# Sample attention of a decode step: cached inverse rms fetched in the head, rotated keys fetched by whole sequences

## The chip, the cores and the metric

One NeuronCore of a Trainium2 chip runs the whole program. The metric is the device time of one execution in microseconds. The kernel before took 4427.2 us (median of three runs, 4423.87 to 4427.71).

The engines are called as the profile calls them: PE is TensorE's matmul and PEld its weight load, DVE is VectorE, ACT is ScalarE, POOL is GpSimd, SP is SyncE. SP, ACT and POOL also issue DMAs.

## What is computed

One layer of a decoder trunk on 512 prompt tokens and on 8 sample sequences of 8 tokens each. A sample sequence attends to 2048 cached tokens, which lie in 16 pages of 128 tokens; a page table says which. Three things are cached of a token: a latent of 256 numbers, a rotated key of 64 and, for each of 8 heads, the inverse rms of the key. The part of the reference that the change touches:

```python
lat_p = lat_pool[page_table].reshape(B, past, MLA_KV_RANK)
kr_p = kr_pool[page_table].reshape(B, past, MLA_ROPE)
ir_p = ir_pool[page_table].reshape(B, past, MLA_HEADS)
def scores(lat, krr, ir):
    s = jnp.einsum("bthr,bsr->bhts", q_lat, lat) + jnp.einsum("bthd,bsd->bhts", q_rope, krr)
    return s.astype(F32) * jnp.transpose(ir, (0, 2, 1))[:, :, None, :].astype(F32) * MLA_SCALE
p = jax.nn.softmax(s_all, -1).astype(c.dtype)
o_lat = jnp.einsum("bhts,bsr->bthr", p[..., :past], lat_p) + jnp.einsum("bhts,bsr->bthr", p[..., past:], c)
```

The order in which the cached tokens of a sequence are taken doesn't change the result, as long as the three things are taken in one order. Beside the attention the layer has a gated linear attention, an output projection, an expert layer (for every token and each of 8 heads, 16 rows of `peer_u` and 16 rows of `peer_v`, chosen by scores) and a gated embedding.

## The kernel before, in words

**Tiles.** The tokens are five tiles: four of 128 prompt tokens and one of the 64 sample tokens. The mixers (both attentions and the output projection) run in three groups of tiles, `GROUPS = [[0], [1, 2], [3, 4]]`; the sample tile is in the last one.

**The stream of expert rows.** The expert layer is 36 units of 16 rows on each of two sides, 1152 gathers of 128 x 8 KB. POOL issues each one as an indirect DMA into a ring of 8 buffers (line 2420), in the order of `GATHERS`: 16 of `peer_u`, 16 of `peer_v`, in turn. A gather waits until the row 8 places ahead of it has been used. DVE uses each with one instruction: a dot product for `peer_u` (line 1871), a multiply and add into `total` for `peer_v` (line 1896).

**The weave.** DVE's other work, the mixers of groups 1 and 2 and the routing, is a list of 705 steps between the rows. `ROWS_BEFORE` says for each step how many rows are used before it. DVE executes in this order: a step that has to wait holds up the rows behind it. `STEPS_BEFORE` does the same for ACT, and `PAGES_BEFORE` says ahead of which gather POOL issues each page transfer. In the first group `CHAIN_BEFORE_PIECE` and `CHAIN_BEFORE_COPY` place pieces of the next group's input projection on PE and ACT. All these tables are numbers written out by hand or by a planner.

**The sample attention.** A sequence b has two halves, u = 2b and 2b + 1, of 8 pages each. For each u POOL issues three indirect DMAs (line 2402): latents (128 pieces of 8 KB), rotated keys (128 of 2 KB) and inverse rms (128 of 256 bytes). There are five page buffers; from u = 5 on POOL first waits for `olat_psum`, the end of PE's `weighted` of the sequence that last used the buffer, and u = 3 waits for the prepared `w_uk` (`sprep_psum`), whose bytes lie in buffers 3 and 4. The first transfer waits for the end of the prompt attention.

PE's program (lines 963 to 1073): `w_uk` is transposed and applied to the queries (lines 972, 983); then for each quarter n of a sequence `turn(n + 1)` (transposes, lines 1000 and 1001, behind the wait for the pages), `score(n)` (1012 to 1014), and one of `softmax_max` (1027), `spread_max` (1031), `weighted` (1040 to 1044), `turn_weighted` (1052) of the sequence before. ACT evacuates each turn (2242 to 2244) and takes the exponentials (2251). DVE's steps of a sequence: `scaled` twice (1515, the product with the inverse rms), `top_rows` (1522 to 1528), `top_all` (1533 to 1538), `normed` (1544, 1545). The tile `smask` (line 1524) is loaded with the constants at the start; SP loads `w_uk` (line 621) once the prompt attention has ended.

**The head.** SP issues the page table, the constants and the first rows of x. DVE works out from the page table which cache row each partition fetches (lines 1839 to 1843) and signals `page_rows_ready`. POOL waits for that and then for the end of the first input projection (line 2443).

Of the kernel before, what the change touches and what calls it, by code (L numbers as in the profile page):

```python
# [27 lines left out]
P = 128  # L28
# [14 lines left out]
PAGE_BUFS = 5  # L43
H_MLA, NOPE, ROPE, DV = 8, 128, 64, 128
# [53 lines left out]
CHAIN_BEFORE_COPY = [  # L98
    4, 7, 17, 26, 34, 39, 44, 47, 53, 61, 83, 90, 103, 108, 150, 150, 150]
# [35 lines left out]
for _u in range(UNITS):  # L135
# [40 lines left out]
STEPS_BEFORE = [  # L176
    0, 16, 29, 64, 74, 100, 108, 119, 138, 138, 154, 161, 187, 217, 240, 267, 284, 296, 299, 311, 322, 326, 330, 330,
    330, 330, 330, 345, 345, 345, 345, 345, 345, 345, 363, 364]


def constants():
# [36 lines left out]
    c["in_page"] = (i % 16).astype(np.float32)[:, None]  # L218
    c["which_page"] = (i[:, None] // 16 == np.arange(HALF)[None, :]).astype(np.float32)
# [4 lines left out]
def build(nc, a, o, c):  # L224

    ctx = ExitStack()
    with ctx:
# [17 lines left out]
        tab = sb("tab", [P, NLEV * P + DEC_B * NS + 2 * T * ROPE + 2 * P + NS + DEC_B])  # L245
# [8 lines left out]
        lev, smask = table(NLEV, P), table(DEC_B, NS)  # L254
# [4 lines left out]
        page_ids = sb("page_ids", [P, 2 * DEC_B * HALF], I32)  # L259
        page_rows = sb("page_rows", [P, 2 * DEC_B], U32)  # L260
        in_page = sb("in_page", [P, 1])
        which_page = ring[:, 1, 0:HALF]
        page_f = ring[:, 2, 0:2 * DEC_B * HALF].rearrange("p (u q) -> p u q", q=HALF)
        page_at = ring[:, 3, 0:2 * DEC_B]
# [108 lines left out]
        for _ in range(PAGE_BUFS):  # L373
            pages_sb.append((carve(HALF, KVR), carve(HALF, ROPE), carve(HALF, H_MLA)))
# [4 lines left out]
        unit = HALF * (KVR + ROPE + H_MLA)  # L379
# [126 lines left out]
        def _(e):  # L506
# [1989 lines left out]
```

## Time and profile before

| | |
|---|---|
| median of three runs | 4427.2 us |
| the profiled execution, its time | 4432.46 us |
| the profiled execution, its span | 4430.7 us |
| DVE busy | 3288.9 us (74%) |
| PE busy | 2274.9 us (51%) |
| POOL busy | 2182.4 us (49%) |
| ACT busy | 516.6 us (12%) |
| DMA engines, bytes moved | 1599.50 MB, mean 361 GB/s |

The span runs from the first to the last instruction. Times in rows are from the start of the span. A busy share is an average over stages with different limits, so each stage is read by itself: the stretches of busy time, then who waited for whom in that stretch, then the instructions in the order of time. In a line of waits the first name is the one that waited. In a timeline a bracket at the end gives the engine's idle time ahead of the instruction and what ended it.

### The profile page before, as it was taken

Reading aid. Unit: us, or ns where it says so; the run is one execution under the profiler, and the core shown is the slowest. Engines: PE = TensorE matmul, PEld = TensorE weight load, DVE = VectorE, ACT = ScalarE, POOL = GpSimd, SP = SyncE. Lnnn points to the kernel's source line nnn. Section 1 sums busy time; section 2 is a strip of 40 time slices with the busy share of each in tenths; the row PEclk is TensorE's granted clock in tenths of the full one; section 3 lists DMA queues with packets and bytes.
Section 4 is the critical chain, followed back from the end, with each engine's and each line's share of the span. In section 5 each row is a group of like instructions: output and inputs, shape, how many; then the busy total and the mean of one; then the engine's idle time right before and its main releaser. Section 6 shows DMA issues by size and latency. Waiting matters only on the chain.

```text
span 4430.7 us, 24002 instructions
## 1 busy us (share of the span) xinstructions
PE 2274.9 (51%) x8206; PEld 1357.4 (31%) x8206; DVE 3288.9 (74%) x3698; ACT 516.6 (12%) x1093; POOL 2182.4 (49%) x1232
## 2 busy tenths in 40 slices
PE   8999715424989482678882339720000570000916
PEld 4457403222475131366662213620000230000402
DVE  0130699898566988866889875699999879988682
ACT  2120102122012001211111110100000100001000
POOL 0000365644231546566775563435668547877370
PEclk9999856556999796767665559865555785555957
DMA  8667889988996999979898999998899999999995
GB/s 285 245 234 273 322 351 351 381 360 322 420 388 269 410 414 411 360 284 361 317 379 355 370 367 421 419 366 332 353 399 405 404 422 423 422 403 421 422 418 184
DMA packets 261537, 1599.50 MB, mean 361 GB/s; under 512 B 28019, under 2 KB 49715, under 8 KB 92134
## 3 DMA queue, kind: packets, MB, share of 16 engines
q0 software_dynamic: 176448, 1268.30, 70.8%
q1 hardware_dynamic: 83078, 320.63, 19.2%
q10 hardware_dynamic: 1888, 9.03, 0.5%
q8 instruction: 65, 1.06, 0.1%
q14 instruction: 58, 0.48, 0.0%
HBM read 1554.75 MB, written 42.56 MB: 361 GB/s over the span
## 4 chain that ended last, share of the span: by engine, by line
PE 33%; DVE 27%; DMA 15%; POOL 14%; issue 7%; ACT 2%; SPq 1%; another core or an unknown queue 0%; DVEq 0%; ACTq 0%; POOLq 0%
PE bank L796 15%; POOL ring L2420 13%; DVE total L1896 9%; DVE ring L1871 8%; DMA ring<-in_peer_v,idx_all 5%; PE bank L1208 4%; PE bank L1171 4%; DMA ring<-in_peer_u,idx_all 4%; DMA front<-z_dram 1%; PE bank L770 1%; PE bank L850 1%; POOL front L2402 1%; PE bank L1040 1%; DMA front<-in_cache_k_inv_rms,page_rows 1%; PE bank L1014 1%
## 5 line engine op out<-in xcount | busy, mean ns | idle before, releaser
L1896 DVE SCALAR_TENSOR_TENSOR total<-ring,gate_all,total 128x2048 f32<-128x2048 f32 x571 | 1342.0, 2350 | 190.9 <-DMA ring<-in_peer_v,idx_all 166.4
L2420 POOL DMA_INDIRECT ring<-in_peer_u,idx_all x576 | 1062.8, 1845 | 822.6 <-DVE dots L1871 352.8
L1871 DVE CUSTOM_DVE_ANT_0 ring<-ring,xrow 128x2048 f32<-128x2048 f32 x576 | 1298.2, 2286 | 205.3 <-DMA ring<-in_peer_u,idx_all 202.5
L2420 POOL DMA_INDIRECT ring<-in_peer_v,idx_all x576 | 1003.0, 1741 | 746.4 <-DVE total L1896 327.6
L796 PE MATMUL bank<-front 128*128 128x512 f32 (+3 forms) x2048 | 896.1, 595 | 77.2 <-ACT front L2009 71.8
L770 PE MATMUL bank<-inv_diag,front 128*128 128x128 f32 (+1 forms) x336 | 66.3, 382 | 1286.7 <-DVE inv_diag L1294 1218.7
L796 PEld LDWEIGHTS bank<-front 128*128 128x128 f32 (+1 forms) x2048 | 356.6, 178 | 605.7 <-issue 600.6
L770 PEld LDWEIGHTS bank<-inv_diag,front 128*128 128x128 f32 (+1 forms) x336 | 63.0, 290 | 1292.3 <-DVE inv_diag L1294 1214.2
L1171 PE MATMUL bank<-front 128*128 128x128 f32 (+2 forms) x1536 | 256.7, 329 | 19.1 <-DMA front<-in_peer_w_q 17.4
L1171 PEld LDWEIGHTS bank<-front 128*128 128x128 f32 x1536 | 239.5, 192 | 37.8 <-DMA front<-in_peer_w_q 20.3
L2443 POOL DMA_DIRECT2D ring<-in_w_in x12 | 10.8, 902 | 366.4 <-PE bank L1208 239.2
L1292 DVE RECIPROCAL st<-st 128x1 f32<-128x1 f32 (+1 forms) x20 | 3.2, 161 | 219.2 <-ACT st L1961 219.2
L1208 PE MATMUL bank<-ring 128*128 128x490 f32 x384 | 163.8, 574 | 2.1 <-ACT front L2009 2.1
L2364 ACT ACTIVATE dots<-dots 128x16 f32<-128x16 f32 x36 | 7.7, 215 | 997.9 <-DVE dots L1871 954.1
L834 PE MATMUL bank<-ident,front 128*128 128x128 f32 (+1 forms) x20 | 4.6, 380 | 184.8 <-DVE front L1342 93.1
L1000 PE MATMUL bank<-ident,front 128*128 128x128 f32 x256 | 75.5, 397 | 40.6 <-DMA front<-in_cache_k_inv_rms,page_rows 34.8
L1208 PEld LDWEIGHTS bank<-ring 128*128 128x128 f32 x384 | 70.4, 190 | 74.9 <-issue 71.8
L2380 POOL DMA_DIRECT2D xrow<-xn_dram x6 | 3.4, 576 | 179.1 <-DMA z_dram<-total 102.5
L1116 PE MATMUL bank<-front 128*128 128x128 f32 (+1 forms) x288 | 42.7, 321 | 90.8 <-DVE front L1605 79.6
L1487 DVE MAX8 front<-front 128x8 f32<-128x128 f32 (+1 forms) x80 | 19.2, 280 | 91.7 <-ACT front L2219 91.1
L1331 DVE TENSOR_TENSOR g_mla<-g_mla 128x128 f32<-128x128 f32 x1 | 0.3, 291 | 100.5 <-DMA g_mla<-in_qk_gain_q 100.5
L1040 PE MATMUL bank<-front 128*64 128x256 f32 x256 | 69.7, 440 | 7.9 <-ACT front L2251 7.9
(306 smaller groups left out, 2889.4 us busy)
## 6 DMA issues: line engine op xcount, KB each, us to landing
front<-in_w_in SPq DMA_DIRECT2D x64, 980.0 KB, 6.9
front<-in_w_out SPq DMA_DIRECT2D x48, 1024.0 KB, 9.1
front<-in_peer_w_q SPq DMA_DIRECT2D x48, 1024.0 KB, 13.5
front<-in_w_ple_gate SPq DMA_DIRECT2D x48, 1024.0 KB, 9.0
ring<-in_w_in POOLq DMA_DIRECT2D x12, 1960.0 KB, 10.1
front<-in_w_uq SPq DMA_DIRECT2D x6, 1536.0 KB
ring<-in_peer_u,idx_all POOLq DMA_INDIRECT x576
ring<-in_peer_v,idx_all POOLq DMA_INDIRECT x576
```

The lines of the kernel that those rows point to most:

```text
L770: mm = e.matmul(out, row, inv_diag[:R, :R], start=True, stop=True)
L796: mm = e.matmul(bank[4 * sl + c][:R, 0:ncol], XT[:, k, sl * P:sl * P + R], W[:, n % SLABS, c * ncol:(c + 1) * ncol], start=(k == 0), stop= ...
L850: mm = e.matmul(bank[j][:R, 0:2 * QK], cqT[:, slot(t), k, 0:R], wq[:, k, j * 2 * QK:(j + 1) * 2 * QK], start=(k == 0), stop=(k == 3))
L1000: e.transpose(bank[k][:, j * P:(j + 1) * P], latb[:, i, k * P:(k + 1) * P], ident[:, :])
L1014: mm = e.matmul(S, lt[0:ROPE, 2, j * P:(j + 1) * P], qrT[0:ROPE, b, :], start=False, stop=True)
L1040: e.matmul(bank[7][0:NS, 0:KVR], pTs[:, pg, :], latb[:, pg % HALF, :], start=(pg == 0), stop=False)
L1171: mm = e.matmul(bank[j][:, 0:ntok], W[:, n % SLABS, at:at + P], XT[:, k, 0:ntok], start=(k == 0), stop=(k == KD - 1))
L1208: mm = e.matmul(bank[6 + sl][:, 0:IN_BANK], xt[:, k, sl * P:(sl + 1) * P], chunk(n)[:, k % 8, :], start=(k == 0), stop=(k == KD - 1))
L1871: e.tensor_tensor_reduce(out=ring[:, b, :], in0=ring[:, b, :], in1=xrow[:, t % 2, :], scale=1.0, scalar=0.0, op0=ALU.mult, op1=ALU.add, ac ...
L1896: e.scalar_tensor_tensor(out=total, in0=ring[:, b, :], scalar=c1, in1=total, op0=ALU.mult, op1=ALU.add).then_inc(s("summed"), 1)
L2402: e.indirect_dma_start(out=dst.rearrange("p i d -> p (i d)"), out_offset=None, in_=a[pool][0].rearrange("n (r i) d -> (n r) (i d)", r=16), ...
L2420: e.indirect_dma_start(out=ring[:, k % RING, :], out_offset=None, in_=a[("peer_u", "peer_v")[side]][0], in_offset=bass.IndirectOffsetOnAxi ...
```

## The change

- **Inverse rms**: eight transfers, one for a sequence (128 pieces of 512 bytes), issued by POOL in the head right after `page_rows_ready`, into a tile of its own, `page_irms`. DVE waits for them once, ahead of the first `scaled`.
- **Rotated keys**: one transfer for a sequence (128 pieces of 4 KB) into three buffers `kr_sb`, ahead of the latents of its first half; from the fourth sequence on it waits for the last `turn` of the sequence that used the buffer.
- **Latents**: as before, one transfer for a half. The token order changes: a partition holds 16 tokens of a page, of which a half has 8.
- So POOL issues 24 transfers in the attention (8 of keys, 16 of latents) where it issued 48.
- `smask` leaves the constants: SP loads it ahead of `w_uk`, and PE's preparation waits for both. `page_ids` moves into the ring. DVE has two more small instructions in the head.
- All five tables are new. On PE three entries move by one step each within the first group; entries past the end of the chain have no effect. On DVE the 705 steps stay and stand at other rows.

The entries of the tables for the sample attention, by half u and sequence b:

| | before | after |
|---|---|---|
| first `scaled`, rows used | 395 | 397 |
| `normed` of b = 0 to 7, rows used | 409, 420, 435, 448, 462, 476, 490, 500 | 406, 419, 432, 445, 458, 471, 486, 496 |
| end of the sample steps, rows used | 508 | 504 |
| pages of u = 0 to 4, ahead of gather | 390, 396, 396, 399, 399 | 389, 390, 391, 397, 402 |
| pages of u = 5 to 10 | 415, 419, 431, 431, 442, 447 | 414, 415, 424, 424, 437, 442 |
| pages of u = 11 to 15 | 453, 463, 469, 469, 480 | 449, 458, 464, 464, 476 |

```diff
+KR_BUFS = 3
-PAGES_BEFORE = [390, 396, 396, 399, 399, 415, 419, 431, 431, 442, 447, 453, 463, 469, 469, 480]
+PAGES_BEFORE = [389, 390, 391, 397, 402, 414, 415, 424, 424, 437, 442, 449, 458, 464, 464, 476]
...
+        page_irms = sb("page_irms", [P, DEC_B, N_PAGES * H_MLA])
...
+        def pages_landed(u):
+            return 16 * sum(2 - v % 2 for v in range(u % PAGE_BUFS, u + 1, PAGE_BUFS))
...
-            e.dma_start(smask[:, :, :].rearrange("p a b -> p (a b)"), c["smask"]).then_inc(s("consts_loaded"), 16)
...
+                    e.dma_start(smask.rearrange("p a b -> p (a b)"), c["smask"]).then_inc(s("sample_w_loaded"), 16)
                     e.dma_start(wuk_f, a["w_uk"][0].rearrange("(k p) h d -> p k (h d)", p=P)).then_inc(s("sample_w_loaded"), 16)
...
-                        e.wait_ge(s(f"pages_landed{u % PAGE_BUFS}"), 16 * 3 * (u // PAGE_BUFS + 1))
+                        e.wait_ge(s(f"pages_landed{u % PAGE_BUFS}"), pages_landed(u))
...
-                    ir = pages_sb[(2 * b + half) % PAGE_BUFS][2].rearrange("p g h -> p (g h)")
+                    if b == 0 and half == 0:
+                        e.wait_ge(s("page_irms_loaded"), 16 * DEC_B)
+                    ir = page_irms[:, b, half * HALF * H_MLA:(half + 1) * HALF * H_MLA]
...
+            def pages(dst, pool, tokens, at):
+                return e.indirect_dma_start(out=dst, out_offset=None,
+                                            in_=a[pool][0].rearrange("n (r i) d -> (n r) (i d)", i=tokens),
+                                            in_offset=bass.IndirectOffsetOnAxis(ap=page_rows[:, at:at + 1], axis=0))
...
-                    for dst, pool in zip(pages_sb[u % PAGE_BUFS], ("cache_kv_latent", "cache_k_rope", "cache_k_inv_rms")):
-                        e.indirect_dma_start(out=dst.rearrange("p i d -> p (i d)"), out_offset=None,
...
+                    b = u // 2
+                    if u % 2 == 0:
+                        if b >= KR_BUFS:
+                            e.wait_ge(s("latT_psum"), 4 * (b - KR_BUFS) + 4)
+                        pages(kr_sb[b % KR_BUFS].rearrange("p i d -> p (i d)"), "cache_k_rope", 2 * HALF, b)\
                             .then_inc(s(f"pages_landed{u % PAGE_BUFS}"), 16)
+                    pages(pages_sb[u % PAGE_BUFS].rearrange("p i d -> p (i d)"), "cache_kv_latent", HALF, DEC_B + u)\
+                        .then_inc(s(f"pages_landed{u % PAGE_BUFS}"), 16)
...
             e.wait_ge(s("page_rows_ready"), 1)
+            for b in range(DEC_B):
+                pages(page_irms[:, b, :], "cache_k_inv_rms", 2 * HALF, b).then_inc(s("page_irms_loaded"), 16)
```

## Rows read from the trace of the kernel before

**Rows 1.** Busy time by stretch; a count follows each engine, then PE clock, DMA share.
```profile
core 0: us, PE busy (x) PEld busy (x) DVE busy (x) ACT busy (x) POOL busy (x), PEclk, DMA share, GB/s
1957.00:2330.00 373.00, 312.08 (x1648) 251.25 (x1646) 291.83 (x245) 61.91 (x115) 273.87 (x140) 0.69 0.85 335
...
2900.00:3450.00 550.00, 9.84 (x79) 9.18 (x77) 535.04 (x733) 12.41 (x28) 339.12 (x191) 0.51 0.92 371
3450.00:4340.00 890.00, 273.25 (x712) 132.39 (x712) 734.86 (x509) 45.68 (x111) 564.84 (x301) 0.66 1.00 412
```

**Rows 2.** Waits of DVE, 1957 to 2330: total us, times, longest us.
```profile
DVE ring L1871 <- DMA ring<-in_peer_u,idx_all: 21.2, 3, 12.2
DVE front L1538 <- PE bank L1031: 16.2, 2, 12.3
DVE ms L1533 <- PE bank L1027: 9.3, 4, 6.0
DVE ms L1544 <- PE bank L1044: 8.8, 4, 4.5
DVE front L1515 <- PE bank L1014: 6.2, 3, 2.3
DVE front L1515 <- remote: 6.0, 1, 6.0
DVE total L1896 <- DMA ring<-in_peer_v,idx_all: 5.7, 3, 3.7
DVE front L1538 <- issue: 2.2, 1, 2.2
```

**Rows 3.** Waits of PE in the same stretch, and two of its six (timeline).
```profile
PE bank L1000 <- DMA front<-in_cache_k_inv_rms,page_rows: 34.8, 6, 12.1
...
2014.31 0.69 PE L1000 MATMUL bank<-ident,front 128*128 128x128 f32 x2 [12.13 <-DMA front<-in_cache_k_inv_rms,page_rows]
...
2215.45 0.69 PE L1000 MATMUL bank<-ident,front 128*128 128x128 f32 x2 [9.60 <-DMA front<-in_cache_k_inv_rms,page_rows]
```

**Rows 4.** POOL's page transfers, 1880 to 2330: count | busy us, mean ns | idle before.
```profile
L2402 POOL DMA_INDIRECT front<-in_cache_k_rope,page_rows x16 | 38.8, 2422 | 4.9 <-issue 4.9
L2402 POOL DMA_INDIRECT front<-in_cache_k_inv_rms,page_rows x16 | 34.9, 2180 | 4.9 <-issue 4.9
L2402 POOL DMA_INDIRECT front<-in_cache_kv_latent,page_rows x16 | 22.7, 1422 | 13.9 <-PE bank L1044 8.9 <-issue 5.0
```

**Rows 5.** Timeline of POOL: five of its issues.
```profile
2000.81 0.94 POOL L2402 DMA_INDIRECT front<-in_cache_kv_latent,page_rows  x1 [0.30 <-issue]
...
2003.31 9.13 POOL L2402 DMA_INDIRECT front<-in_cache_k_inv_rms,page_rows  x1 [0.30 <-issue]
...
2066.19 2.08 POOL L2402 DMA_INDIRECT front<-in_cache_kv_latent,page_rows  x1 [0.30 <-issue]
...
2207.11 6.80 POOL L2402 DMA_INDIRECT front<-in_cache_k_inv_rms,page_rows  x1 [0.30 <-issue]
...
2245.84 0.94 POOL L2402 DMA_INDIRECT front<-in_cache_kv_latent,page_rows  x1 [8.94 <-PE bank L1044]
```

**Rows 6.** Busy time by 10 us; columns as in rows 1.
```profile
1980.00:1990.00 10.00, 10.00 (x71) 6.92 (x70) 10.00 (x12) 0.00 (x0) 9.70 (x2) 0.93 0.29 105
...
2000.00:2010.00 10.00, 2.17 (x13) 1.65 (x13) 7.75 (x9) 0.00 (x0) 9.09 (x4) 0.60 1.00 422
```

**Rows 7.** Timeline of DVE and PE at the start of the sample attention.
```profile
1891.66 26.23 DVE L1896 SCALAR_TENSOR_TENSOR total<-ring,gate_all,total 128x2048 f32<-128x2048 f32 x11
...
1899.78 1.11 PE L972 MATMUL bank<-ident,front 128*128 128x128 f32 x4 [14.68 <-DMA front<-in_w_uk]
...
1941.73 0.69 DVE L1515 TENSOR_TENSOR front<-bank,front 128x512 f32<-128x512 f32 x1 [23.84 <-remote]
```

**Rows 8.** Timeline of the head, and POOL's wait there.
```profile
6.89 0.43 SPq L539 DMA_DIRECT2D tab<-const_smask  x1
...
16.28 1.91 ACT L1960 ACTIVATE front<-front 128x2048 f32<-128x2048 f32 x1 [2.61 <-DMA front<-in_x_prompt]
...
POOL ring L2443 <- PE bank L796: 127.3, 1, 127.3
```

More of the change, by code:

```diff
@@ L92 @@
 CHAIN_BEFORE_PIECE = [
[1 row of a table removed]
[1 row of a table added]
     36, 38, 40, 41, 41, 41, 41, 41, 41, 41, 41, 41, 44, 44, 44, 45, 45, 45, 45, 45, 45, 45, 45, 45, 48, 51, 52, 52,
     56, 56, 56, 56, 56, 56, 56, 56, 56, 56, 56, 56, 56, 58, 78, 78, 78, 78, 78, 80, 83, 100, 116, 132, 148, 149,
[2 rows of a table removed]
[2 rows of a table added]
 CHAIN_BEFORE_COPY = [
-    4, 7, 17, 26, 34, 39, 44, 47, 53, 61, 83, 90, 103, 108, 150, 150, 150]
+    6, 9, 19, 28, 34, 40, 44, 47, 48, 55, 67, 69, 77, 101, 124, 128, 133]
 PASSES = {}
@@ L139 @@
 GATHERS.append((UNITS - 1, 1))
-PAGES_BEFORE = [390, 396, 396, 399, 399, 415, 419, 431, 431, 442, 447, 453, 463, 469, 469, 480]
+PAGES_BEFORE = [389, 390, 391, 397, 402, 414, 415, 424, 424, 437, 442, 449, 458, 464, 464, 476]
 ROWS_BEFORE = [
[30 rows of a table removed]
[30 rows of a table added]
 STEPS_BEFORE = [
-    0, 16, 29, 64, 74, 100, 108, 119, 138, 138, 154, 161, 187, 217, 240, 267, 284, 296, 299, 311, 322, 326, 330, 330,
-    330, 330, 330, 345, 345, 345, 345, 345, 345, 345, 363, 364]
+    0, 9, 30, 70, 80, 94, 110, 119, 138, 142, 142, 167, 187, 227, 245, 266, 283, 297, 298, 319, 321, 325, 330, 330, 330,
+    330, 332, 345, 345, 345, 345, 345, 345, 345, 363, 387]
 def constants():
@@ L217, in constants @@
     c["sin"] = np.concatenate([-sin, sin], -1).astype(np.float32)
-    c["in_page"] = (i % 16).astype(np.float32)[:, None]
-    c["which_page"] = (i[:, None] // 16 == np.arange(HALF)[None, :]).astype(np.float32)
+    c["in_page"] = (i % HALF).astype(np.float32)[:, None]
+    c["which_page"] = (i[:, None] // HALF == np.arange(N_PAGES)[None, :]).astype(np.float32)
     c["iota16"] = np.tile(np.arange(TOPK, dtype=np.float32), (P, 1))
@@ L244, in build @@
         ident = sb("ident", [P, P])
-        tab = sb("tab", [P, NLEV * P + DEC_B * NS + 2 * T * ROPE + 2 * P + NS + DEC_B])
+        tab = sb("tab", [P, NLEV * P + 2 * T * ROPE + 2 * P + NS + DEC_B])
         tab_used = [0]
@@ L252, in table @@
             return ap.rearrange("p (a b) -> p a b", b=shape[1]) if len(shape) == 2 else ap
-        lev, smask = table(NLEV, P), table(DEC_B, NS)
+        lev = table(NLEV, P)
         cosT, sinT = table(T, ROPE), table(T, ROPE)
@@ L258, in build @@
         iota16 = sb("iota16", [P, TOPK])
-        page_ids = sb("page_ids", [P, 2 * DEC_B * HALF], I32)
-        page_rows = sb("page_rows", [P, 2 * DEC_B], U32)
+        page_ids = ring[:, 4, 0:DEC_B * N_PAGES].bitcast(I32)
+        page_rows = sb("page_rows", [P, 3 * DEC_B], U32)
+        page_irms = sb("page_irms", [P, DEC_B, N_PAGES * H_MLA])
         in_page = sb("in_page", [P, 1])
-        which_page = ring[:, 1, 0:HALF]
-        page_f = ring[:, 2, 0:2 * DEC_B * HALF].rearrange("p (u q) -> p u q", q=HALF)
-        page_at = ring[:, 3, 0:2 * DEC_B]
+        which_page = ring[:, 1, 0:N_PAGES]
+        page_f = ring[:, 2, 0:DEC_B * N_PAGES].rearrange("p (u q) -> p u q", q=N_PAGES)
+        page_at = ring[:, 3, 0:3 * DEC_B]
         eps = sb("eps", [P, 1])
@@ L373, in build @@
         for _ in range(PAGE_BUFS):
-            pages_sb.append((carve(HALF, KVR), carve(HALF, ROPE), carve(HALF, H_MLA)))
+            pages_sb.append(carve(HALF, KVR))
+        smask = carve(DEC_B, NS)
+        kr_sb = [carve(N_PAGES, ROPE) for _ in range(KR_BUFS)]
         pTs = carve(N_PAGES + 1, NS)
@@ L378, in build @@
         olr, smax, sdiag, ones = carve(KVR), carve(NS), carve(NS), carve(P)
-        unit = HALF * (KVR + ROPE + H_MLA)
+        unit = HALF * KVR
         wuk_f, w_ukT = carve(KVR // P, H_MLA * NOPE, at=half0 + 3 * unit), carve(H_MLA, KVR)
@@ L530, in query_slabs @@
                                 .rearrange("(k p) n -> p k n", p=P)).then_inc(s(f"w_landed{n % SLABS}"), 16)
-            e.dma_start(page_ids[:, :], a["page_table"].rearrange("b n -> (b n)").partition_broadcast(P)).then_inc(s("page_ids_loaded"), 16)
+            e.dma_start(page_ids, a["page_table"].rearrange("b n -> (b n)").partition_broadcast(P)).then_inc(s("page_ids_loaded"), 16)
             e.dma_start(which_page, c["which_page"]).then_inc(s("page_ids_loaded"), 16)
@@ L964, in sample_attention @@
             def sample_attention():
-                e.wait_ge(s("sample_w_loaded"), 16)
+                e.wait_ge(s("sample_w_loaded"), 32)
                 for h in range(H_MLA):
@@ L991, in turn @@
                     u = n // 2
-                    latb, krb, _ = pages_sb[u % PAGE_BUFS]
+                    latb, krb = pages_sb[u % PAGE_BUFS], kr_sb[u // 2 % KR_BUFS]
                     if n % 2 == 0:
-                        e.wait_ge(s(f"pages_landed{u % PAGE_BUFS}"), 16 * 3 * (u // PAGE_BUFS + 1))
+                        e.wait_ge(s(f"pages_landed{u % PAGE_BUFS}"), pages_landed(u))
                     if n:
@@ L1000, in turn @@
                             e.transpose(bank[k][:, j * P:(j + 1) * P], latb[:, i, k * P:(k + 1) * P], ident[:, :])
-                        mm = e.transpose(bank[2][0:ROPE, j * P:(j + 1) * P], krb[:, i, :], ident[:, :])
+                        mm = e.transpose(bank[2][0:ROPE, j * P:(j + 1) * P], krb[:, u % 2 * HALF + i, :], ident[:, :])
                     mm.then_inc(s("latT_psum"), 1)
@@ L1038, in weighted @@
                     for pg in range(N_PAGES):
-                        latb = pages_sb[(2 * b + pg // HALF) % PAGE_BUFS][0]
+                        latb = pages_sb[(2 * b + pg // HALF) % PAGE_BUFS]
                         e.matmul(bank[7][0:NS, 0:KVR], pTs[:, pg, :], latb[:, pg % HALF, :], start=(pg == 0), stop=False)
@@ L1066, in sample_attention @@
                     part(DEC_B - 1)
-                e.wait_ge(s("sample_w_loaded"), 32)
+                e.wait_ge(s("sample_w_loaded"), 48)
                 e.wait_ge(s("olatT_sb"), DEC_B)
@@ L1183, in queries @@
                         mm.then_inc(s("key_scores"), 1)
-            e.wait_ge(s("consts_loaded"), 16 * 14)
+            e.wait_ge(s("consts_loaded"), 16 * 13)
             for side in range(2):
@@ L1836, in _ @@
             e.memset(eps[:, :], EPS).then_inc(s("fills_ready"), 1)
-            e.wait_ge(s("consts_loaded"), 16 * 14)
+            e.wait_ge(s("consts_loaded"), 16 * 13)
             e.wait_ge(s("page_ids_loaded"), 32)
-            link(e.tensor_copy(page_f, page_ids[:, :].rearrange("p (u q) -> p u q", q=HALF)))
-            link(e.tensor_tensor(page_f, page_f, which_page.unsqueeze(1).to_broadcast([P, 2 * DEC_B, HALF]), ALU.mult))
-            link(e.tensor_reduce(page_at, page_f, AX, ALU.add))
-            link(e.tensor_scalar(page_at, page_at, 16.0, in_page[:, :], ALU.mult, ALU.add))
+            link(e.tensor_copy(page_f, page_ids.rearrange("p (u q) -> p u q", q=N_PAGES)))
+            link(e.tensor_tensor(page_f, page_f, which_page.unsqueeze(1).to_broadcast([P, DEC_B, N_PAGES]), ALU.mult))
+            link(e.tensor_reduce(page_at[:, 0:DEC_B], page_f, AX, ALU.add))
+            link(e.tensor_scalar(page_at[:, 0:DEC_B], page_at[:, 0:DEC_B], float(HALF), in_page[:, :], ALU.mult, ALU.add))
+            halves_at = page_at[:, DEC_B:3 * DEC_B].rearrange("p (u h) -> p u h", h=2)
+            mark(e.tensor_scalar(halves_at[:, :, 0], page_at[:, 0:DEC_B], 2.0, None, ALU.mult))
+            link(e.tensor_scalar(halves_at[:, :, 1], page_at[:, 0:DEC_B], 2.0, 1.0, ALU.mult, ALU.add))
             e.tensor_copy(page_rows[:, :], page_at).then_inc(s("page_rows_ready"), 1)
@@ L2390, in pages_until @@
                     if u == 0:
-                        e.wait_ge(s("page_rows_ready"), 1)
                         e.wait_ge(s("pv_done"), HH * len(PHALVES))
```

2 lines of the change are left out of this document (removed), and 64 rows, old and new, of tables (CHAIN_BEFORE_PIECE, ROWS_BEFORE).

## The prediction

> **What bounds the kernel now.** I read the stretches of busy time first. From 2900 us to 3450 us DVE is busy for 535 of 550 us, so there the row instructions themselves set the pace; from 3450 us to 4340 us the DMA share is 1.00, so there the bytes of the gathers and weights do [rows 1]. In neither stretch does the sample attention run. What happens in it reaches the end only as a shift: it comes later or earlier to these two stretches, which then take the same rows and bytes in the same time.
>
> The sample attention lies between 1890 and 2330 us. In its main stretch, 1957 to 2330 us, no resource is full: PE 312 of 373 us, DVE 292, POOL 274, DMA share 0.85 [rows 1]. DVE has 373 - 292 = 81 us without work, and that is what can be won, because DVE executes rows and attention steps in one fixed order. Next I read who ended these waits. PE steps of the attention ended 48.7 us (the six lines that name PE, "remote" or issue: 16.2 + 9.3 + 8.8 + 6.2 + 6.0 + 2.2), late gathers 26.9 us (21.2 + 5.7) [rows 2]. Then PE: it idles 373.0 - 312.1 = 60.9 us there, and for 34.8 us of it, six times, it stands ahead of `turn` because pages have not landed [rows 3]. The named transfer is always the inverse rms, which is simply the last of the three issued. Last POOL: the 48 page transfers took 38.8 + 34.9 + 22.7 = 96.4 us of it, 2.01 us each, and 0.30 us of issue between two [rows 4]. One issue takes 0.94 us when DVE is idle, 2.08 us beside running rows, and up to 9.13 us in a run of dot products [rows 5].
>
> **The change, part by part.**
>
> *Page transfers in the loop.* From u = 5 on, 33 transfers become 16 (11 of latents, 5 of keys). At 2.01 + 0.30 us each, 17 fewer are 39 us of POOL's time. POOL is not what ends last in this stretch, so the gain has to be followed to the two waits. An odd u now needs one issue, not three. Of PE's six waits, the first (12.13 us) has POOL's 9.13 us issue in it, but also a full DMA queue: the share is 0.29 from 1980 to 1990 us and 1.00 from 2000 to 2010 us [rows 3, 5, 6]. The latents still stand behind the gathers issued just before. One gather fewer is ahead of them in the new table (414 for 415): 1.05 MB at 422 GB/s [rows 6], 2.5 us. I take 2.5 of the 12.1. The other five waits, 34.8 - 12.1 = 22.7 us, I take as gone. The last of them, 9.60 us, had a third issue of 6.80 us that now doesn't exist [rows 3, 5], and the new table places the pages of u = 7 to 15 four to seven gathers earlier. So PE loses 25.2 of its 60.9 us of idle time. DVE's waits for PE should shrink in that proportion: 48.7 x 25.2 / 60.9 = 20.2 us. Bounds: 0, if other PE waits take their place, and 27.8 us (48.7 x 34.8 / 60.9), if all six go.
>
> *Late gathers.* The 26.9 us of [rows 2] come where POOL is held by page issues. Half the issues, half the waits: -13.4 us. Against it stands a new wait of POOL. A page of gather slot n is reached once row n - 9 is used. Compared with the row ahead of which `normed` stands, which marks the end of the `weighted` that POOL must wait for, the pages of u = 7, 9, 11, 13, 15 were reached 2 rows after and 2, 4, 2, 5 rows before; now 4, 4, 5, 3 and 4 rows before. POOL would then block at `olat_psum` with the gathers queued behind it, and DVE waits for those. It blocked once so far, 8.94 us [rows 5]. The price of one such block is at most the 5.7 us that DVE waited for `peer_v` rows [rows 2]. I take two new ones, +11.4 us. The part sums to -2.0 us; bounds -26.9 (no late gather, no block) and +9 (four new blocks).
>
> *Start of the attention.* DVE stands 23.84 us ahead of the first `scaled` [rows 7]. That step moves from row 395 to 397, and a row takes 26.23 / 11 = 2.38 us [rows 7], so two rows now fill 4.8 us of it. `smask` on SP ahead of `w_uk` costs 0.43 us of issue [rows 8] and 0.26 MB at 422 GB/s, 0.6 us, while PE waits for `w_uk` [rows 7]: +1.0. Pages of u = 1 come some five gathers earlier, but the chain from `w_uk` on ends later than they do, so nothing for that. Sum -3.8 us; bounds -4.8 and 0.
>
> *Head.* Eight issues of 0.94 + 0.30 us are 9.9 us of POOL, inside a wait of 127.3 us [rows 8]; they cost nothing unless that wait were under 10 us. DVE's two added instructions lie in its wait for the first rms. The DMA queue gets 0.52 MB more and 0.26 MB less, +0.6 us at 422 GB/s, while x, which lands at 16.28 us, starts one issue and 0.26 MB earlier, -1.0 us [rows 8]. I take 0; bounds -1 and +2.
>
> *Other tables.* They reorder the same work. DVE's 705 steps stay, PE's shift by single steps. The trace of before cannot show what that gives; I take 0, with 0.2% (9 us) either way.
>
> *Sum.* -20.2 - 2.0 - 3.8 + 0 + 0 = -26.0 us. DMA idles 0.15 x 373 = 56 us in this stretch [rows 1], so it can deliver the same bytes in 26 us less. The profiled execution took 4432.5 us, 5.3 us above the median of the runs. So 4406.5 profiled, and 4401 us as a median.
>
> **The rivals.**
>
> *Given back at POOL.* POOL issues fast only while DVE idles: 0.94 against 2.08 us [rows 5]. If DVE's 20 us of idle time go, some 16 issues (20 / 1.24) become slow, 16 x 1.14 = 18 us of POOL, against 39 us that it saves. That speaks against a full return. For it speak the issues of 6 to 9 us, which come in dot products without an idle DVE; if three more of them come, the gathers are late by what the chain gained. Then about 4424 us, within 0.2% of now. The Trainium skill, page "SBUF — State Buffer", section "SBUF: two separate sides", says that VectorE and GpSimd share a port pair as an exclusive lock, held for a whole instruction, so that descriptors issued from GpSimd starve. The 2.08 us beside a row agrees with it; the 9.13 us is several rows long, more than one instruction's hold. By that rule taken to its end, a busier DVE always pays in later gathers, which is this rival.
>
> *Slower: POOL blocked too early.* The mechanism is the new wait above, now at all five odd pages. The ring holds 8 rows, 8 x 2.38 = 19.0 us. Take off a page issue and a gather issue (2.08 each) and the gather's transfer (2.5): 12.3 us. A block longer than that is lost one for one. If PE's chain stays as late as now, blocks of 20 us cost 7.7 us each, 38.5 in all, against 24 won: 4427 + 14.5 = 4441 us. Against it: the one block in the trace lasted 8.94 us, under that point.
>
> *All of it goes.* 27.8 + 26.9 + 3.8 = 58.5 us: 4369 us. It needs every late gather to vanish, though they occur in other stages too, without pages.
>
> *Not what it says.* Should the page transfers between 1890 and 2330 us not number 24, or the other eight not lie ahead of 127 us, the sum is void; I see nothing for it.
>
> **How the numbers follow.** The forecast (4387 to 4416) has 0.52, all of it 0.12, given back 0.20, blocked 0.16. A measurement of this kernel can tell about 0.2% (9 us) from no change. Faster by more: 0.52 + 0.12 = 0.64; within: 0.20; slower by more: 0.16. The range goes from 4369 to 4442: it leaves out about 0.06 below and 0.09 above.
>
> **What would show it.** PE's waits ahead of line 1000 fall from 34.8 us to about 10. The waits of DVE for PE fall to about 29 us in a stretch about 25 us shorter. POOL's page issues there number 24 and sum to about 50 us. POOL's waits for line 1044 rise from one to about three, each under 12 us. If DVE's waits for gathers rise above 27 us instead, one of the first two rivals holds: the second if POOL waits for line 1044, the first if its issues of over 4 us multiply. If DVE's idle time in the attention falls by 26 us and the total doesn't, the tables elsewhere took it. The head should reach its first weights at the same time within 2 us.

## The result and the profile after

The changed kernel takes 4365.4 us (median of four runs, 4364.24 to 4371.93) against 4426.4 us for the kernel before in the same runs (four, 4423.87 to 4427.71). The ratio is 0.9866, 95% interval 0.9849 to 0.9883: 59 us less, 52 to 67. The prediction was 4401 us, with a range from 4369 to 4442. The time lies below it, 4 us under the rival "All of it goes" (4369).

The profiled execution took 4364.66 us with a span of 4362.9 us. Line 1000 is now 1009, 1515 is 1526, 1871 and 1896 (the rows) are 1885 and 1910, 2402 (the pages) is 2399. Busy time by stretch, columns as in [rows 1]; the first row is the main stretch of the sample attention:

```profile
core 0: us, PE busy (x) PEld busy (x) DVE busy (x) ACT busy (x) POOL busy (x), PEclk, DMA share, GB/s
1945.00:2262.00 317.00, 283.53 (x1579) 227.32 (x1578) 273.33 (x231) 57.83 (x108) 246.36 (x116) 0.74 0.92 372
...
2840.00:3390.00 550.00, 36.63 (x220) 32.43 (x220) 533.54 (x739) 30.05 (x71) 314.86 (x187) 0.54 0.92 371
3390.00:4270.00 880.00, 257.52 (x637) 119.61 (x635) 727.91 (x496) 29.14 (x69) 575.88 (x303) 0.65 1.01 416
```

The main stretch is 317 us long for 373, and DVE has 317 - 273 = 44 us without work in it for 81. Behind it nothing is different in kind: one stretch that DVE fills, one that the DMA queue fills. What the attention wins is kept, as the prediction said. The waits of DVE in the main stretch, total us, times, longest:

```profile
DVE ms L1555 <- PE bank L1053: 12.2, 4, 5.0
DVE front L1526 <- PE bank L1023: 9.3, 3, 5.3
DVE ms L1544 <- PE bank L1036: 7.1, 5, 3.1
DVE total L1910 <- DMA ring<-in_peer_v,idx_all: 5.9, 6, 2.0
DVE ring L1885 <- DMA ring<-in_peer_u,idx_all: 5.6, 5, 2.8
DVE front L1549 <- PE bank L1040: 2.9, 2, 1.7
```

Waits for PE are 31.5 us for 48.7, waits for gathers 11.5 us for 26.9 [rows 2]. PE's wait ahead of `turn`, and POOL's page transfers from 1840 to 2330 us (groups as in [rows 4], then POOL's wait for a free buffer):

```profile
PE bank L1009 <- DMA front<-in_cache_kv_latent,page_rows: 2.5, 2, 1.4
...
L2399 POOL DMA_INDIRECT front<-in_cache_kv_latent,page_rows x16 | 29.2, 1827 | 19.7 <-PE bank L1053 16.1 <-issue 3.7
L2399 POOL DMA_INDIRECT front<-in_cache_k_rope,page_rows x8 | 15.9, 1982 | 2.7 <-issue 2.7
...
POOL front L2399 <- PE bank L1053: 16.1, 4, 6.4
```

PE waits 2.5 us for pages, where it waited 34.8 [rows 3]. The 24 transfers take 45.1 us of POOL, and POOL is blocked four times. The start of the attention, and the first rows of x in the head:

```profile
1883.86 1.11 PE L981 MATMUL bank<-ident,front 128*128 128x128 f32 x4 [14.78 <-DMA front<-in_w_uk]
...
1917.12 0.69 DVE L1526 TENSOR_TENSOR front<-bank,page_irms 128x512 f32<-128x512 f32 x1 [1.97 <-PE bank L1023]
...
1930.47 0.69 DVE L1526 TENSOR_TENSOR front<-bank,page_irms 128x512 f32<-128x512 f32 x1 [12.66 <-PE bank L1023]
...
13.43 1.91 ACT L1974 ACTIVATE front<-front 128x2048 f32<-128x2048 f32 x1 [0.41 <-DMA front<-in_x_prompt]
```

x is there 2.85 us earlier than in [rows 8], and DVE's first row instruction starts at 486.8 us for 488.5.

**Where the 68 us of the two profiled spans lie** is seen by counting row instructions in DVE's timeline. Instruction number 384 starts at 1877.9 us for 1891.7 (13.8 us earlier), number 504, behind the attention, at 2272.2 for 2331.3 (59.1), the last at 4269.2 for 4337.0 (67.8). So about 14 us were won before the attention began, 45 us in it, and some 9 us behind it. The prediction had 26 us, all in it. These are two single executions, 68 us apart where the medians are 61.

### The profile page after: what moved, and what is told of

It is laid out like the page before. It is cut to its first block, busy times and chain, and to the rows that moved or that the text cites. A ratio compares the mean times of both kernels' runs of the same rounds, so it can differ in the third digit from the quotient of the medians.

```text
span 4362.9 us, 23978 instructions
## 1 busy us (share of the span) xinstructions
PE 2257.7 (52%) x8206; PEld 1345.0 (31%) x8206; DVE 3291.2 (75%) x3700; ACT 514.9 (12%) x1092; POOL 2173.5 (50%) x1216
## 3 DMA queue, kind: packets, MB, share of 16 engines
q10 hardware_dynamic: 1888, 9.03, 0.5%
## 4 chain that ended last, share of the span: by engine, by line
DVE 30%; PE 26%; DMA 19%; POOL 16%; issue 7%; ACT 2%; SPq 0%; DVEq 0%; ACTq 0%; POOLq 0%
POOL ring L2442 15%; PE bank L805 10%; DVE ring L1885 10%; DVE total L1910 9%; DMA ring<-in_peer_u,idx_all 9%; DMA ring<-in_peer_v,idx_all 5%; PE bank L1180 4%; PE bank L1217 2%; PE bank L859 1%; PE bank L779 1%; PE bank L1049 1%; PE bank L1009 1%; PE bank L1023 1%; DVE front L1665 1%; DMA out_gla_s<-front 1%
## 5 line engine op out<-in xcount | busy, mean ns | idle before, releaser
L2442 POOL DMA_INDIRECT ring<-in_peer_u,idx_all x576 | 1047.3, 1818 | 796.5 <-DVE dots L1885 361.1
L2442 POOL DMA_INDIRECT ring<-in_peer_v,idx_all x576 | 1053.3, 1829 | 718.0 <-DVE total L1910 338.8
L805 PEld LDWEIGHTS bank<-front 128*128 128x128 f32 (+1 forms) x2048 | 356.2, 178 | 595.4 <-issue 590.2
L1180 PEld LDWEIGHTS bank<-front 128*128 128x128 f32 x1536 | 240.0, 192 | 37.7 <-DMA front<-in_peer_w_q 19.3
L1125 PE MATMUL bank<-front 128*128 128x128 f32 (+1 forms) x288 | 45.3, 332 | 102.7 <-DVE front L1616 77.0
L1496 DVE MAX8 front<-front 128x8 f32<-128x128 f32 (+1 forms) x80 | 19.3, 281 | 92.5 <-ACT front L2233 91.8
L1125 PEld LDWEIGHTS bank<-front 128*128 128x128 f32 (+1 forms) x288 | 43.0, 242 | 105.9 <-DVE front L1616 78.0
```

The lines of the kernel that those rows point to most:

```text
L805: mm = e.matmul(bank[4 * sl + c][:R, 0:ncol], XT[:, k, sl * P:sl * P + R], W[:, n % SLABS, c * ncol:(c + 1) * ncol], start=(k == 0), stop= ...
L1125: mm = e.matmul(dst, l, r, start=True, stop=True)
L1180: mm = e.matmul(bank[j][:, 0:ntok], W[:, n % SLABS, at:at + P], XT[:, k, 0:ntok], start=(k == 0), stop=(k == KD - 1))
L2442: e.indirect_dma_start(out=ring[:, k % RING, :], out_offset=None, in_=a[("peer_u", "peer_v")[side]][0], in_offset=bass.IndirectOffsetOnAxi ...
```

## The experiments

Times are given as ratios to the kernel before in the same runs, with the 95% interval, and in us as that ratio of 4424. Waits are read from one traced execution of each kernel. "Inside" means DVE's steps 395 to 453, the page table and ACT's units 13 to 15.

### Tables and transfers apart

Four kernels: the old transfers with the new tables outside the attention (t1), the new transfers with the new tables inside only (t2), the new transfers with all old tables (t3), the old transfers with all new tables (t4). The edit of t3:

```diff
-PAGES_BEFORE = [389, 390, 391, 397, 402, 414, 415, 424, 424, 437, 442, 449, 458, 464, 464, 476]
+PAGES_BEFORE = [390, 396, 396, 399, 399, 415, 419, 431, 431, 442, 447, 453, 463, 469, 469, 480]
...
```

and so with the other four tables; t1, t2 and t4 exchange the entries named above in the same way.

> The kernel before with its 48 page transfers, and of the change only the tables outside the sample attention (DVE steps 0 to 394 and 454 to 704, the first group's chains, ACT's entries for units 0 to 12 and 16 to 35). Theory A, the place where the time went names its cause: the two traces differ by 13.8 us ahead of row 384, by 45.3 us between rows 384 and 504 and by some 9 us behind it, and the tables outside bring the first and the third, so about 4426 - 21 = 4405 us. Theory B, other tables are worth nothing, as the prediction took it, and the 13.8 us come with the moved transfers: 4426 us, 9 us either way.

> The changed kernel with the tables of the kernel before outside the sample attention; inside it (DVE steps 395 to 453, the pages, ACT's units 13 to 15) the new ones. Theory A: 4365 + 21 = 4386 us, and row 384 at the time of the kernel before within 3 us. Theory B: 4365 us, and row 384 some 12 us earlier than before.

> The changed kernel with all five tables of the kernel before, so the transfers alone. If the transfers carry the 45 us of the sample attention by themselves, 4386 us as with the new tables inside it. If they only make room that the tables then use (DVE's rows between two steps are as many as before, so its steps come as late), 4400 to 4412 us: the waits of DVE for late gathers go, 15 us, and those for PE stay above 40 us. If PE's page waits were not the cause at all, 4426 us.

> The kernel before with all five tables of the change, so the tables alone, with 48 page transfers, each page up to seven gathers earlier than it was. Theory A: the 21 us of the tables outside and nothing inside, 4405 us; inside, the 48 transfers keep PE waiting at line 1000 for about 30 us. If the earlier pages were what emptied PE's waits, and not their number, 4365 to 4375 us. If POOL blocks for free buffers as in the prediction's slower rival, above 4410 us.

Measured: t1 0.9969 (0.9956 to 0.9981), 14 us less; t2 0.9884 (0.9868 to 0.9901), 51 us; t3 0.9944 (0.9928 to 0.9961), 25 us; t4 0.9897 (0.9872 to 0.9922), 46 us. Theory A holds in part: the new tables outside bring 14 us by themselves, where it had 21, and t2's row 384 is at 1889.1 us, 2.6 us from before. But t2's time, 4373 us, lies between Theory A (4386) and Theory B (4365), so on top of the rest these tables are worth 8 us, which is within the noise. t3, at 4399 us, came out as its second alternative. The transfers alone bring 25 us, and the new tables alone, with all 48 transfers, bring more than that. The 45 us inside are not the transfers' alone.

The two parts overlap: 25 and 46 us make 71, and both together bring 59. On top of the new tables the transfers are worth 13 us (t4 against the changed kernel), and there the intervals overlap.

The waits of DVE in t3, from row 384 to row 504 (1886 to 2301 us), and PE's for pages:

```profile
DVE front L1528 <- PE bank L1025: 45.8, 7, 15.2
DVE ms L1546 <- PE bank L1038: 11.8, 5, 6.6
DVE ms L1557 <- PE bank L1055: 10.1, 4, 4.8
DVE front L1551 <- PE bank L1042: 9.4, 3, 3.9
DVE ring L1887 <- DMA ring<-in_peer_u,idx_all: 9.2, 1, 9.2
DVE front L1535 <- PE bank L1034: 2.4, 4, 1.6
DVE total L1912 <- DMA ring<-in_peer_v,idx_all: 1.6, 2, 1.3
...
PE bank L1011 <- DMA front<-in_cache_kv_latent,page_rows: 19.0, 4, 8.7
```

With fewer transfers and old tables DVE still waits 79.5 us for PE, but only 10.8 us for gathers. In t4 it is the other way round (its four executions took 4370, 4372, 4390 and 4392 us, and the trace is of the one at 4390):

```profile
DVE front L1517 <- PE bank L1016: 21.7, 5, 14.7
DVE ring L1873 <- DMA ring<-in_peer_u,idx_all: 18.9, 12, 5.4
DVE total L1898 <- DMA ring<-in_peer_v,idx_all: 18.7, 5, 6.7
DVE ms L1535 <- PE bank L1029: 9.9, 5, 5.6
...
PE bank L1002 <- DMA front<-in_cache_k_inv_rms,page_rows: 11.2, 5, 5.7
```

42 us for PE and 37.6 us for gathers. The same sums for every kernel of the study, from row 384 to row 504, in us; "start" is the idle time ahead of the first two `scaled`, "loop" the other waits of DVE for PE (lines with "remote" or issue among them):

| kernel | start | loop | gathers | PE for pages | POOL for a buffer | less than before |
|---|---|---|---|---|---|---|
| before | 35.8 | 50.8 | 26.9 | 34.8 | 8.9 | |
| changed | 14.6 | 31.5 | 17.9 | 2.5 | 16.1 | 59 |
| changed, again | 14.9 | 29.4 | 16.0 | 0.4 | 11.6 | 56 |
| t1, tables outside | 31.6 | 56.3 | 8.9 | 25.8 | 6.2 | 14 |
| t2, transfers, tables inside | 16.2 | 33.5 | 19.2 | 1.5 | 14.7 | 51 |
| t3, transfers alone | 28.1 | 51.4 | 10.8 | 19.0 | 8.5 | 25 |
| t4, tables alone | 15.0 | 27.0 | 37.6 | 11.2 | 6.3 | 46 |
| t5, changed, old page table | 15.2 | 85.7 | 7.5 | 45.3 | 1.2 | 15 |
| t6, changed, old steps inside | 21.6 | 41.1 | 28.7 | 6.8 | 39.5 | 35 |
| t7, before, new page table | 10.5 | 39.6 | 46.9 | 5.0 | 43.7 | 11 |
| t8, changed, 16 more transfers | 14.5 | 23.9 | 39.7 | 4.5 | 6.6 | 51 |
| t9, changed, keys by halves | 16.9 | 22.2 | 27.5 | 3.7 | 7.5 | 50 |
| t10, before, new chain tables | 38.2 | 52.1 | 18.8 | 33.7 | 5.3 | 4 |
| t11, before, new rows ahead | 37.2 | 45.7 | 21.2 | 36.7 | 6.1 | 14 |
| v1, changed, 5 rows at the start | 3.1 | 28.9 | 17.5 | 2.0 | 13.1 | 61 |
| v2, v1 and 7 rows more | 4.6 | 26.9 | 15.3 | 3.7 | 17.4 | 58 |
| v3, v1 with later steps moved | 7.2 | 33.0 | 13.7 | 1.9 | 13.0 | 71 |
| v4, changed, three steps at row 593 | 15.0 | 31.9 | 21.0 | 5.5 | 19.8 | 56 |

Four kernels do the same in this stretch: before, t1, t10 and t11. They show how far single traces differ: start 31.6 to 38.2 us, loop 45.7 to 56.3, gathers 8.9 to 26.9, PE for pages 25.8 to 36.7, and the stretch itself 423 to 440 us. So the start and the loop of the kernels with all new tables inside have clearly fallen. The gathers of t3 have not clearly fallen: its 10.8 us lie within that spread.

### Pages and steps apart

```diff
-PAGES_BEFORE = [390, 396, 396, 399, 399, 415, 419, 431, 431, 442, 447, 453, 463, 469, 469, 480]
+PAGES_BEFORE = [389, 390, 391, 397, 402, 414, 415, 424, 424, 437, 442, 449, 458, 464, 464, 476]
```

This is t7, on the kernel before. t5 does the reverse on the changed kernel; t6 gives the changed kernel the old steps inside, with the new pages.

> The changed kernel with one table of the kernel before, the one that places the page transfers among the gathers. Theory P: the pages' place is what emptied PE's waits at the start of `turn`. Then PE waits about 19 us for pages again, as with all old tables, the first two `scaled` of DVE have some 28 us of idle time ahead of them for 15, and the time is 4365 + 25 = 4390 us. Theory R: the rows that lie between DVE's steps are what matters; then 4365 to 4370 us.

> The changed kernel with the new place of the pages, but DVE's steps 395 to 453 (the sample attention) and ACT's entries of units 13 to 15 where the kernel before had them, so up to 6 rows more between them. Theory P: 4365 to 4372 us, since PE's chain is as early as in the change and DVE has more rows to cover it. Theory R: about 4390 us, and DVE's waits for PE of 75 us and more from row 384 to row 504.

> The kernel before with one table changed: its 48 transfers stand where the change puts its pages. Theory P: the start's idle time falls from 36 to about 15 us and PE's page waits from 35 to about 11, as with all new tables: about 4426 - 30 = 4396 us. Theory R: 4426 us, 9 us either way. If the early transfers only push the gathers back, or POOL blocks for free buffers longer than 12 us (the prediction's slower rival): 4430 us or more.

Measured: t5 0.9967 (0.9956 to 0.9977), 15 us less than before; t6 0.9920 (0.9902 to 0.9938), 35 us; t7 0.9975 (0.9964 to 0.9985), 11 us. Neither theory holds by itself: undoing the steps or the pages costs the change 24 or 44 us. t6, at 4389 us, is where Theory R had it; t5 (4409) and t7 (4413) are where no alternative had them. They are a pair. With old pages and new steps (t5) DVE comes earlier than the pages do: PE waits 45.3 us for them, more than before. With new pages and old steps POOL comes too early. In t7, 1895 to 2318 us:

```profile
DVE ring L1872 <- DMA ring<-in_peer_u,idx_all: 26.2, 12, 10.1
DVE total L1897 <- DMA ring<-in_peer_v,idx_all: 20.7, 9, 6.8
...
PE bank L1001 <- DMA front<-in_cache_k_inv_rms,page_rows: 5.0, 1, 5.0
...
POOL front L2403 <- PE bank L1045: 43.7, 4, 18.4
```

PE's page waits are gone (5.0 us), but POOL stands 43.7 us for free buffers with the gathers queued behind it, and DVE waits 46.9 us for gathers. This is the mechanism of the prediction's slower rival, at the place it named, but not its result: t7 is 11 us faster than before, since DVE's waits for PE (start and loop) fall by more, from 86.6 to 50.1 us.

### The number of transfers

```diff
+                    pages(again[:, u, :], "cache_k_inv_rms", 2, DEC_B + u).then_inc(s("page_irms_loaded"), 16)
```

This line, behind each transfer of latents, is t8. In t9 the rotated keys have five buffers of half sequences and come with every u, 32 transfers for 24.

> The changed kernel with 16 more small transfers in the loop, one behind each page of latents (64 bytes of each of 128 rows of the inverse rms, into memory that nobody reads), for which nobody waits: 40 transfers for 24. Theory N, the number of POOL's issues is what costs: 16 x 2.38 = 38 us of POOL, the gathers come later, DVE waits about 35 us for them between rows 384 and 504 for 18, and the time is about 4381 us, that of the old transfers with the new tables. Theory L, only the landing that PE waits for costs: 4365 us, 6 us either way.

> The changed kernel with the rotated keys by half sequences again, 32 page transfers in the loop for 24, the inverse rms still in the head. If every issue costs alike (16 more gave 8.8 us), 8 more give some 4 us: 4370 us, with gather waits of about 28 us. If larger key transfers delay the first pages, as each first half now lands with 4 KB of keys per row for 2 KB, halves are the better form: 4360 us or less.

> The changed kernel once more, beside the three others of this call: 4365 us, 6 us either way, and in its trace from row 384 to row 504 about 50 us of DVE's waits for PE and 18 us for gathers, if the trace shown is typical; up to 10 us more or less of either where single waits fall differently.

Measured: t8 0.9885 (0.9869 to 0.9902), t9 0.9888 (0.9872 to 0.9905), the changed kernel again 0.9873 (0.9856 to 0.9890). The times of t8 and t9 are 5 to 10 us above the changed kernel, and the intervals overlap; t8, at 4373 us, is midway between Theory N (4381) and Theory L (4365). The waits are clearer. The second trace of the changed kernel has 44.3 us for PE and 16.0 for gathers, 2 us each from the first. Nobody waits for t8's transfers, yet DVE's waits for gathers go from 17.9 to 39.7 us (1.4 us for each issue), and its waits for PE from 46.1 to 38.4; the trace is of the longest of its four executions. t9, with half as many more, stands at 27.5 us. So a page transfer costs the gathers behind it, as theory N has it, and part of that comes back in DVE's waits for PE. Whether it is POOL's time or the packets in the DMA queue that delays them was not tested apart.

### Which outer table

```diff
-CHAIN_BEFORE_COPY = [
-    4, 7, 17, 26, 34, 39, 44, 47, 53, 61, 83, 90, 103, 108, 150, 150, 150]
+CHAIN_BEFORE_COPY = [
+    6, 9, 19, 28, 34, 40, 44, 47, 48, 55, 67, 69, 77, 101, 124, 128, 133]
...
```

and PE's pieces likewise, on the kernel before (t10); DVE's steps 0 to 394 and ACT's units 0 to 12 alone (t11).

> The kernel before with the two tables that order the first group's chain (PE's pieces and ACT's copies); nothing else is changed. The trace of all new tables outside the attention is 6.7 us ahead at row 48 and 15 to 23 us ahead from row 216 to row 360. If the chain tables bring the first part: row 48 about 7 us earlier and 4417 us. If they only fit together with the new rows of DVE: 4424 us, 4 us either way.

> The kernel before with DVE's steps 0 to 394 (those ahead of the sample attention) and ACT's entries of units 0 to 12 where the change has them; the chain tables, the attention and all behind it as before. If these rows bring the part between rows 48 and 384: 16 us ahead at row 360 and about 4412 us. If the chain tables bring all of it: 4424 us, 4 us either way.

Measured: t10 0.9992 (0.9982 to 1.0002), no difference that can be told; t11 0.9969 (0.9958 to 0.9979), 14 us less, as much as all outer tables (t1). DVE's rows ahead of the attention, with ACT's entries, bring it, as the first alternative had it: in t11 row 48 starts 4.9 us earlier, row 360 16.8 us, row 384 9.5 us. Which of the entries do it was not tried.

### What ends last now

DVE idles 12.66 us between the first two `scaled`, which stand at the same row. v1 puts five rows there and moves the later steps and pages with them (the new list is wrapped here as the old one):

```diff
-    381, 394, 397, 397, 397, 398, 399, 401, 402, 406, 408, 408, 409, 410, 413, 414, 419, 420, 420, 421, 422, 426, 427,
+    381, 394, 397, 402, 402, 403, 404, 406, 407, 411, 413, 413, 414, 415, 418, 419, 424, 425, 425, 426, 427, 431, 432,
...
```

v2 puts seven more rows at later waits. v3 is v1 with the five rows' distance kept up to row 593 (v1 gives it up at row 538) and three steps at row 593 moved to rows 600, 600 and 603; v4 has those three alone.

> The changed kernel with five rows more between the first two `scaled` of the sample attention (397 and 402 for 397 and 397), and all later steps of it, the pages from u = 5 on and ACT's entries moved with them. DVE idles 12.66 us ahead of the second `scaled`, and five rows take 5 x 2.38 = 11.9 us. If they have landed by then, and what is won is kept to the end: 4365 - 11 = 4354 us. If the DMA queue, at a share of 1.02 there, is what paces these rows, they come no earlier and the wait reappears as waits for gathers: 4365 us, 5 us either way.

> As the run with five rows at the start, and seven rows more at four later waits of DVE for PE (two ahead of `normed` of b = 0, one and two ahead of `normed` and the second `scaled` at b = 2 and 3, one each at the ends of b = 4 and 5). Covering these waits of 12 us: 4345 us if the rows are there; if the gathers are what ends last now, no faster than the run with five, and DVE's waits for gathers rise from 18 us to 30 us or more.

> As the run with five rows at the start, but all later steps up to the one at row 593 keep the five rows' distance (there it ended at row 538, where DVE's wait for ACT grew from 5.0 to 12.4 us), and three steps at row 593, which DVE reaches 15.5 and 8.4 us too early, stand at rows 600, 600 and 603. If DVE's fixed order is what gave the 15 us back: they stay, and some 20 us of idle time at row 593 go, so 4363 - 15 - 20 = 4328 us. If the rows' landing paces everything from row 504 on: no faster than 4355 us.

> The changed kernel with nothing but the three steps at row 593 moved to rows 600, 600 and 603. If the idle 23.9 us there can be filled with rows and are not needed again further on: 4363 - 20 = 4343 us. If the steps at rows 631 to 673 then come too late for PE, which waits for them: 4363 us, 5 us either way.

Measured: v1 0.9862 (0.9846 to 0.9879), v2 0.9869 (0.9852 to 0.9887), v4 0.9873 (0.9856 to 0.9890): the changed kernel's time, all three. v3 0.9840 (0.9821 to 0.9860): 71 us less than before, 11 to 15 less than the two measurements of the changed kernel, whose intervals it just overlaps. That is 4353 us, between the alternatives of 4328 and of 4355 or more. In v1 the five rows did land and were used (the second `scaled` starts at 1930.56 us, 1929.98 in the changed kernel), and row 504 came 14 us earlier. Here is the first step of the next attention part at row 538, first in the second profile of the changed kernel, then in v1:

```profile
2382.91 0.68 DVE L1584 TENSOR_SCALAR front<-bank 64x512 f32<-64x512 f32 x1 [4.96 <-ACT front L2181]
```

```profile
2382.85 0.68 DVE L1586 TENSOR_SCALAR front<-bank 64x512 f32<-64x512 f32 x1 [12.39 <-ACT front L2183]
```

The chain behind the attention ends at the same moment. The rows that DVE had done earlier were missing as cover there: 7.4 us more of waiting for ACT, and 7.5 us more for gathers from 2250 to 2515 us (16.1 for 8.6). With the step moved (v3) the wait for ACT is gone from there, but the gathers are as late: from row 504 to that step's old place at row 538 DVE waits 9.3 us for them in v3, 9.0 in v1 and 1.5 in the changed kernel. So by these traces about half of v1's gain went to DVE's fixed order and about half to the landing of rows. v2, with more rows moved ahead, waits 23.8 us at that step. Whether v3 is faster than v1 can't be told, since their intervals overlap. Moving the steps at row 593 won nothing: in v4 the 23.9 us of waiting for ACT went, and 22.2 us of the same wait stood at row 634.

## Why the prediction missed

**What was right.** Most of the gain comes in the sample attention, and it is kept behind it. The head costs nothing. There are 24 transfers with 45.1 us of issue (about 50 foretold). POOL is blocked by `weighted` four times (about three foretold), 6.4 us at the longest, and no price of these blocks, all under the rival's 12.3 us, can be seen. DVE's waits for PE in the main stretch went to 31.5 us (29 foretold).

**Step 1, the loop chain: right size, wrong cause.** The prediction gave -20.2 us to the missing transfers. The changed kernel has -19.3 (50.8 to 31.5), but the transfers alone +0.6 (t3, within the spread of kernels like before). They nearly halve PE's page waits (34.8 to 19.0), and DVE's waits for PE don't follow. What emptied both waits is the pair of tables inside: -23.8 us with 48 transfers (t4). The failed step is the proportion from PE's waits to DVE's. It assumed that a page issued where it was would land earlier, and the text counted the pages' new place as support where it was the cause.

**Step 2, late gathers: mis-sized.** Forecast -2.0 us, as -13.4 for fewer issues and +11.4 for two new blocks. Measured -9.0 (26.9 to 17.9). How much of it the transfers gave at the old tables isn't shown: t3 has 10.8 us, but t1, with 48 transfers and the old tables inside, has 8.9. With the new tables the number of transfers does count: 37.6 us of waits at 48 (t4), 39.7 at 40 (t8), 27.5 at 32 (t9) and 16.0 to 21.0 at 24 (the changed kernel twice, t2, v4). So the new tables make gathers late, and fewer transfers take that away again. The new blocks came, four for one (16.1 us for 8.9); their price can't be read apart from this.

**Step 3, the start: mis-sized.** Forecast -3.8 us, measured 35.8 to 14.6, -21.2. Two rows more are 4.8, as foretold. 8.6 us: from the end of the wait for `w_uk` to the first `scaled` it is 41.9 us before and 33.3 in the changed kernel. These are the last matmuls that this `scaled` needs, before and in the changed kernel:

```profile
1932.79 0.43 PE L1014 MATMUL bank<-front 64*128 64x64 f32 x2
```

```profile
1916.65 0.43 PE L1023 MATMUL bank<-front 64*128 64x64 f32 x2
```

By these records PE's chain is no shorter: it ends 33.4 us behind `w_uk` before and 33.2 us now. In the changed kernel `scaled` starts at once. In the kernel before it starts 8.5 us after them, and the trace has no record of what released it ("remote" in [rows 7]). So the cause stays open. The pages of u = 1 don't show as the cause: in the kernel before, PE's `turn` of u = 1 starts at 1926.48 us without a gap. The prediction's "nothing for that" stands so far. The other kernels don't settle it: in t7 and t8 DVE has no idle time ahead of the first `scaled`, and in t4 and t9 the first `score` takes 6.5 us for 4.0, at a granted clock of 0.50 (1.2 GHz). 2.1 us: `w_uk` comes earlier in relation to row 384 (6.0 us behind it for 8.1). The remaining 5.8 us are waits for two gathers ahead of it (1.05 and 4.77 us), which took the place of idle time and are no gain.

**Step 4, other tables: failed.** Forecast 0, with 9 us either way; measured -14 us (t1, t11), and another -32 for the new tables inside (t4 against t1), for which the forecast had no term of their own. The trace of before did show what such a table can be worth: DVE's 81 us without work stand at places that the tables choose.

**The sum.** For the transfers alone, the steps give -7.7 + 0.6 - 16.1 = -23.2 us, measured -25, forecast -26. That the total for that part was hit is luck: the forecast had -20.2 of it in the loop, where t3 shows nothing, and t3's -16.1 for gathers is within the spread of kernels like before. The miss of the whole is the tables.

**The rivals.** "All of it goes" had the total by luck and not the mechanism: 17.9 us of gather waits remain, and 14 us were won outside. "Given back at POOL" didn't occur in the change: DVE's waits for PE fell from 86.6 to 46.1 us, its waits for gathers stayed within those of kernels like before, and issues of over 4 us between the first `scaled` and row 504 were seven, for eight to eleven in those kernels. With 48 transfers a part of it is there: in t4 gather waits are 37.6 us. The rule that stood beside it (the Trainium skill, "SBUF — State Buffer", section "SBUF: two separate sides") has the shared port pair held for a whole instruction. That a busier DVE always pays in later gathers is the prediction's own step from there, and these traces speak against it: it depends on how many issues POOL has. "POOL blocked too early" didn't occur in the change but is real: t6 and t7 show it, with blocks of up to 18.4 us, over the 12.3 us from which it should cost, and 28.7 and 46.9 us of gather waits. Both kernels are still faster than before.

## What to carry to other kernels

In a kernel whose engines follow orders written out by hand, a change of work and its new order are two changes: cost the new order by itself, from the idle time that the order places. Page transfers and the steps that use them have to move together; a page that comes early blocks POOL's gathers, one that comes late holds PE, and each shows as DVE waiting for somebody else. Rows pulled into an idle gap are missing later, so follow them to the next wait that they covered. And a wait read from one trace needs a second one: kernels that did the same in the attention differed by 18 us in their waits for gathers.

## What the runs showed of the hardware

An indirect DMA issue of POOL beside a run of dot products lasted as long as the run: all eleven issues of over 4 us in the trace of the changed kernel end 0.81 or 0.82 us after the last dot product of their run. Two of them (timelines of POOL and DVE):

```profile
2061.42 9.03 POOL L2399 DMA_INDIRECT front<-in_cache_kv_latent,page_rows  x1 [0.30 <-issue]
2069.57 1.27 DVE L1549 TENSOR_TENSOR front<-front,bank 128x1088 f32<-128x1088 f32 x1
...
2184.12 14.18 POOL L2442 DMA_INDIRECT ring<-in_peer_v,idx_all  x1 [0.31 <-issue]
2197.42 1.27 DVE L1549 TENSOR_TENSOR front<-front,bank 128x1088 f32<-128x1088 f32 x1
```

Both issues end 0.88 us after the first instruction that is no dot product starts (2061.42 + 9.03 - 2069.57 and 2184.12 + 14.18 - 2197.42). That is about the 0.94 us of an issue beside an idle DVE, whether four or six dot products of 2.28 us lay ahead. The Trainium skill ("SBUF — State Buffer", section "SBUF: two separate sides") has the port pair that VectorE and GpSimd share held for a whole instruction. Here an issue doesn't end between two instructions that follow each other at once. That the port pair is what holds it was not tested.
